# Gate logits of a hybrid encoder layer as 2x2 block products of seven half-size products each

## The chip, the cores and the metric

One core of one Trainium2 chip runs the whole program. The metric is the device time of one execution in microseconds (us). Three runs of the kernel before gave 1637.2, 1637.41 and 1639.66 us, median 1637.41. A difference of about 0.2% (3.3 us) is what a measurement of this kernel can tell from no change.

## The reference

One encoder layer is applied to 64 + 2048 = 2112 tokens of width 1024. The tokens go through an RMSNorm, and then through one projection whose columns feed two mixers and two gates. What matters here is the end of the layer:

```python
p = rms_norm(x, norm_g) @ w_in            # (T, 1024) @ (1024, 5376)
aq, ak, av, ag, bq, bfg, bi, bg, ma, mb = split_projection(p)   # ma, mb: 1024 columns each
...                                        # attn_o: windowed attention, rec_o: gated recurrence, 4 heads
ya = (attn_o * silu(ag)) @ w_ba            # 512 -> 1024
rn = rec_o * rsqrt(mean(rec_o * rec_o, axis=-1) + EPS) * g_norm
yb = (rn * silu(bg)) @ w_bb                # 512 -> 1024
merged = sigmoid(ma) * ya + sigmoid(mb) * yb
return x + merged @ w_o                    # then a final RMSNorm
```

The gate logits `ma` and `mb` are two plain 1024 x 1024 products on the normed tokens. All arrays are float32.

## The kernel before

The 2112 tokens are worked in three groups of T = 704 (11 chunks of 64). The first two groups are two passes of a loop, the third is written out after it. In a group everything lies channel-first: 128 channels on the partitions, tokens along the free axis, in two halves (`SUBS`) of 320 and 384 tokens.

To keep float32 accuracy, each operand is split into a high part (`x_hi`, `w_hi`) and the rest (`x_lo`, `w_lo`), both fp32r, and each product is three matmuls (`three_pass`, L964 to L966: hi·hi, lo·hi, hi·lo). A projection block is 128 output channels: 8 input tiles x 3 passes x 2 token halves = 48 matmuls. There are 42 of these in a group: `ak`, `av`, `aq0..3`, four heads of `bf`, `bq`, `bi`, `bg`, `ag0..3`, and eight each of `ma` and `mb`.

A weight block of 512 KB comes by one DMA into `w_raw` (SP, L366), ScalarE copies it to `w_hi` (`high`, L465), GpSimd subtracts and overwrites it with `w_lo` (`low`, L434). Four slots rotate, so blocks are prepared one to two ahead of their use.

The order of work is one list per group (`steps`), and every engine walks this list in order and does its own part of each step; semaphores tie the engines together. A `proj` step is PE's product of a block half into one of the PSUM banks 0, 1, 2, used in rotation; the `evac` step is the reading of it by ScalarE and VectorE. Between them lie the attention and recurrence steps. At the end of a group the list goes:

- `ag0..ag3`, eight halves n = 0..7. Each eviction is a sigmoid on ScalarE into `raw` (L560) and four VectorE instructions (L807 reads PSUM and frees the bank, L812, and the split L731, L732 into `ga_hi`, `ga_lo`). Between the halves stand the recurrence of the last head (h = 3): `kend_t`, `v_t`, `scores_b`, `update`, `read_out` (PE L1121, L1125) and `sum_sq` (PE L1136, which needs `sq_lo` of VectorE, L909), and after n = 4 VectorE's `finish` of head 2 (reciprocal L916, L917, L919, L731, L732). `finish` of head 3 follows ag3.
- for j = 0..7: `ma`j, `mb`j, `ya`j, `yb`j, two halves each, all in the rotation of banks 0, 1, 2. ScalarE takes the sigmoids into `sig_a`, `sig_b` (L646), VectorE multiplies them with `ya`, `yb` (L926, L933), adds (L937) and splits the sum into `m_hi`, `m_lo`. The weights of `ya` and `yb` come as one block `wab`j.
- the output projection `out` (L1154 to L1156), residual and final norm, with the fetch and the norm of the next group's tokens inside it.

## Time and profile before

| | |
|---|---|
| median of three runs | 1637.41 us |
| span of the profiled execution | 1637.8 us, its own time |
| PE busy | 1568.5 us (96%) |
| DVE (VectorE) busy | 905.0 us (55%) |
| ACT (ScalarE) busy | 578.5 us (35%) |
| POOL (GpSimd) busy | 444.5 us (27%) |
| mean granted TensorE clock | 0.988 of full |
| HBM traffic | 75 GB/s over the span |

PE is TensorE's matmuls, PEld its weight loads, which run beside them. A row of the timeline gives the start and the length of an instruction in us, its engine, its line in the kernel, output and inputs, and in brackets the engine's idle time before it and who ended it. The drawn length of a matmul is longer than its share of the stream; the distance from one start to the next is what a matmul costs. DVE, ACT and POOL each work their own list strictly in order.

### The profile page before, as it was taken

The numbers are of one execution on the slowest core, as the hardware profiler recorded it, in microseconds if no ns is written. First come the engines' busy times: TensorE is split into PE (matmuls) and PEld (weight loads), VectorE is DVE, ScalarE is ACT, GpSimd is POOL, SyncE is SP. The second block draws the span as 40 slices with busy tenths as digits, with TensorE's granted clock in tenths as the row PEclk, the third lists the DMA queues.
The fourth block names the chain that finished last, engine by engine and source line by source line (L and its number), as shares of the span: only waits on it lengthen the run. The fifth ranks groups of instructions, "written<-read, shape, count | busy, mean of one in ns | idle before, by whom it ended". The sixth has DMA issues, their size and how long they took to land.

```text
span 1637.8 us, 24796 instructions
## 1 busy us (share of the span) xinstructions
PE 1568.5 (96%) x9651; PEld 1467.3 (90%) x9651; DVE 905.0 (55%) x1306; ACT 578.5 (35%) x1118; POOL 444.5 (27%) x190
## 2 busy tenths in 40 slices
PE   4999999999999899999999999999999999999997
PEld 3988899999996698989999999779988999999975
DVE  7667887812237356878782222745687868222123
ACT  5255443321223334555331212343455533121212
POOL 3321122232324222212213332423221222333320
PEclk9999999999999999999999999999999999999998
DMA  4211111222243422111112222523111111222231
...
DMA packets 44855, 124.35 MB, mean 76 GB/s; under 512 B 6208, under 2 KB 17216, under 8 KB 44736
## 3 DMA queue, kind: packets, MB, share of 16 engines
...
## 4 chain that ended last, share of the span: by engine, by line
PE 87%; DVE 9%; issue 2%; ACT 1%; DMA 0%; DVEq 0%; SPq 0%; ACTq 0%
PE bank L964 22%; PE bank L966 22%; PE bank L965 22%; PE bank L1154 4%; PE bank L1156 4%; PE bank L1155 4%; DVE rs L916 2%; PE bank L1125 1%; PE bank L1051 1%; PE bank L1107 1%; PE bank L1069 1%; PE bank L1083 1%; PE bank L1121 1%; DVE x_raw L700 1%; PE bank L1093 1%
## 5 line engine op out<-in xcount | busy, mean ns | idle before, releaser
L434 POOL TENSOR_TENSOR w_lo<-w_raw,w_hi 128x1024 fp32r<-128x1024 f32 x174 | 423.5, 2436 | 1151.8 <-ACT w_hi L465 1151.8
L964 PE MATMUL bank<-x_hi,w_hi 128*128 128x320 f32 (+1 forms) x2016 | 662.5, 329 | 9.5 <-issue 6.0
L966 PE MATMUL bank<-x_hi,w_lo 128*128 128x320 f32 (+1 forms) x2016 | 653.0, 324 | 0.0
L965 PE MATMUL bank<-x_lo,w_hi 128*128 128x320 f32 (+1 forms) x2016 | 652.7, 324 | 0.0
L964 PEld LDWEIGHTS bank<-x_hi,w_hi 128*128 128x128 f32 x2016 | 382.1, 190 | 18.9 <-issue 9.0
L965 PEld LDWEIGHTS bank<-x_lo,w_hi 128*128 128x128 f32 x2016 | 382.2, 190 | 0.1
L966 PEld LDWEIGHTS bank<-x_hi,w_lo 128*128 128x128 f32 x2016 | 381.7, 189 | 0.0
L465 ACT ACTIVATE w_hi<-w_raw 128x1024 fp32r<-128x1024 f32 x174 | 182.8, 1054 | 166.0 <-DMA w_raw<-in_w 158.6
L926 DVE TENSOR_TENSOR sig_a<-sig_a,bank 128x320 f32<-128x320 f32 (+1 forms) x48 | 25.0, 521 | 343.1 <-PE bank L966 343.1
L1154 PE MATMUL bank<-w_hi,m_hi 128*128 128x512 f32 (+1 forms) x288 | 116.4, 404 | 3.8 <-issue 3.5
L1156 PE MATMUL bank<-w_hi,m_lo 128*128 128x512 f32 (+1 forms) x288 | 113.8, 395 | 0.0
L1155 PE MATMUL bank<-w_lo,m_hi 128*128 128x512 f32 (+1 forms) x288 | 113.7, 395 | 0.0
L646 ACT ACTIVATE sig_a<-bank 128x320 f32<-128x320 f32 (+1 forms) x48 | 22.2, 463 | 200.7 <-PE bank L966 194.8
L947 DVE TENSOR_TENSOR res<-res,bank 128x512 f32<-128x512 f32 (+1 forms) x36 | 24.7, 686 | 111.1 <-PE bank L1156 111.1
L1154 PEld LDWEIGHTS bank<-w_hi,m_hi 128*128 128x128 f32 (+1 forms) x288 | 51.5, 179 | 25.5 <-issue 11.9
L585 ACT ACTIVATE probs<-bank,nmax 128x128 f32<-128x128 f32 x132 | 46.8, 367 | 70.9 <-DVE sarg L846 70.8
L1156 PEld LDWEIGHTS bank<-w_hi,m_lo 128*128 128x128 f32 (+1 forms) x288 | 51.5, 179 | 15.7
L646 ACT ACTIVATE sig_b<-bank 128x320 f32<-128x320 f32 (+1 forms) x48 | 22.2, 462 | 121.2 <-PE bank L966 121.2
L1155 PEld LDWEIGHTS bank<-w_lo,m_hi 128*128 128x128 f32 (+1 forms) x288 | 51.5, 179 | 15.0
L966 PE MATMUL bank<-gb_hi,w_lo 128*128 128x320 f32 (+1 forms) x192 | 62.0, 323 | 0.0
L966 PE MATMUL bank<-ga_hi,w_lo 128*128 128x320 f32 (+1 forms) x192 | 62.0, 323 | 0.0
L965 PE MATMUL bank<-ga_lo,w_hi 128*128 128x320 f32 (+1 forms) x192 | 61.9, 322 | 0.0
...
## 6 DMA issues: line engine op xcount, KB each, us to landing
w_raw<-in_w SPq DMA_DIRECT2D x174, 512.0 KB, 3.6
res<-in_x SPq DMA_DIRECT2D x15, 512.0 KB, 8.2
out_y<-res SPq DMA_DIRECT2D x15, 512.0 KB, 3.6
...
```

The source lines that it names most:

```text
L434: pool.tensor_tensor(w_lo[s][:], w_raw[s][:], w_hi[s][:].bitcast(F32), ALU.subtract).then_inc(w_split, 1)
L465: act.activation(w_hi[s][:], w_raw[s][:], ACT.Copy).then_inc(w_high, 1)
L585: e = act.activation(probs[:, k, i, :], pb[3 + i // 2][:, (i % 2) * P:(i % 2 + 1) * P], ACT.Exp, scale=ATTN_SCALE, bias=nmax[:, k, i:i + 1 ...
L646: act.activation(dst[:, lo:hi], pb[bank][:, 0:hi - lo], ACT.Sigmoid).then_inc(read[bank], 1)
L916: link(dve.reciprocal(rs[:], rs[:]))
L926: dve.tensor_tensor(sig_a[:, lo:hi], sig_a[:, lo:hi], pb[bank][:, 0:hi - lo], ALU.mult).then_inc(read[bank], 1)
L964: pe.matmul(out, w_h, m_h, start=first, stop=False)
L965: pe.matmul(out, w_h, m_l, start=False, stop=False)
L966: return pe.matmul(out, w_l, m_h, start=False, stop=last_of_bank)
L1154: pe.matmul(pb[bank][0:n, :], mh, wh[:, cols], start=(kt == 0), stop=False)
L1155: pe.matmul(pb[bank][0:n, :], mh, wl[:, cols], start=False, stop=False)
L1156: ins = pe.matmul(pb[bank][0:n, :], ml, wh[:, cols], start=False, stop=(kt == KT - 1))
```

## The change

The blocks of a group are reordered to: 26 plain blocks (`PLAIN`, ak to ag3), 16 gate blocks, 8 `wab` blocks, 8 `wo` blocks. The gates no longer use blocks of 48 matmuls. The 1024 input channels are cut in two halves, the 704 tokens in two halves of HT = 352, and the gate columns are taken as pairs of 128-channel blocks: each pair is a 2x2 block product, made of seven half-size products (`OPS`: a11, a22, a12, s3, s2, s1, s4) instead of eight. A half-size product is 4 input tiles x 3 passes = 12 matmuls of 352 columns.

For this, per group, three sums of token quarters are made (`t_mix`, with `x_hi + x_lo` put together again by GpSimd as `x_back`, split on ScalarE as `t_high` and on GpSimd), and one quarter is replaced in place (`t_last`). Per pair, four sums of weight quarters are made by VectorE (`prep`), in one raw buffer `raw_1`, `raw_2` filled by four DMAs of 256 KB. `w_hi` and `w_lo` of three of the slots become a ring of six half blocks, prepared five products ahead. VectorE puts the seven products together from PSUM (`take`), ScalarE takes sigmoids into `sig`, which holds both gates for all channels and overlays the recurrence's buffers. a11 and a12 accumulate in bank 0, s1 and s4 in bank 4, a22, s3, s2 have banks 1, 2, 3.

`read_out` and `sum_sq` of head 3 move behind the products 1 and 6, `finish` of head 3 behind product 8. `ya` and `yb` follow as a stage of their own. The rope tables are loaded at the end of the group before, `fgain` once in each group.

The core of the diff:

```diff
+PAIRS = len(GATES) // 2
+OPS = []
+for pair in range(PAIRS):
+    OPS += [("a11", pair)] + [("s4", pair - 1)] * (pair > 0)
+    OPS += [(n, pair) for n in ("a22", "a12", "s3", "s2", "s1")]
+OPS.append(("s4", PAIRS - 1))
+OP_BANK = {"a11": 0, "a12": 0, "a22": 1, "s3": 2, "s2": 3, "s1": 4, "s4": 4}
+RING, AHEAD = 6, 5
...
     gates = [(f"ag{j}", s) for j in range(A_GROUP) for s in range(2)]
     for n, half in enumerate(gates):
-        parts = [("evac", *half)], recurrence(n, B_HEADS - 1)
+        parts = [("evac", *half)], recurrence(n, B_HEADS - 1) if n < 4 else []
         out += [("proj", *half)] + (parts[1] + parts[0] if n == 1 else parts[0] + parts[1])
-        if n == 4:
-            out.append(("finish", B_HEADS - 2, 0))
-    out.append(("finish", B_HEADS - 1, 0))
+        out += {1: [("t_mix", 0, 0)], 2: [("t_mix", 1, 0)], 3: [("t_high", 0, 0)], 4: [("finish", B_HEADS - 2, 0)],
+                5: [("prep", 0, 0), ("prep", 1, 0)], 7: [("prep", 2, 0), ("prep", 3, 0)]}.get(n, [])
+    out += [("t_last", 0, 0), ("prep", 4, 0)]
+    for n in range(NO):
+        out += [("prep", n + AHEAD, 0)] * (n + AHEAD < NO) + [("prod", n, 0)]
+        out += {1: recurrence(5, B_HEADS - 1), 6: recurrence(7, B_HEADS - 1), 8: [("finish", B_HEADS - 1, 0)],
+                NO - 3: [("fetch", 0, 0)], NO - 1: [("fetch", 1, 0), ("refill", 0, 0)]}.get(n, [])
     for j in range(MERGES):
-        out += [(n, j, s) for n in ("ma", "mb", "ya", "yb") for s in range(2)]
+        out += [(n, j, s) for n in ("ya", "yb") for s in range(2)]
...                                                        # SP: the four loads of a pair
+        def load_pair(g, p, last):
...
+                sp.wait_ge(s_made, 4 * (PAIRS * g + p))
+            sp.dma_start(raw_1[:, 0:4, :], w[b, :, 0:4, :]).then_inc(raw_in[0], 16)
+            sp.dma_start(raw_2[:, 4:8, :], w[b + 1, :, 4:8, :]).then_inc(raw_in[3], 16)
+            if p:
+                sp.wait_ge(w_split, split_count(g, OP["s1", p - 1]))
+            sp.dma_start(raw_2[:, 0:4, :], w[b + 1, :, 0:4, :]).then_inc(raw_in[2], 16)
+            if p:
+                sp.wait_ge(w_split, split_count(g, OP["s4", p - 1]))
+            sp.dma_start(raw_1[:, 4:8, :], w[b, :, 4:8, :]).then_inc(raw_in[1], 16)
...                                                        # POOL
+                if b == NP - 4:
+                    wait_read(pool, g, last, ("attend", NCH - 1, 0), 6)
+                    pool.wait_ge(windows_out, 16 * 4 * (g + 1))
+                    pool.wait_ge(f_used, START + B_HEADS * (g + 1))
+                    x_back(t_sum[:, 2], 1, 1)
+                    x_back(t_top[:, 0], 0, 1)
+                if b == NP - 3:
+                    x_back(t_top[:, 1], 0, 0)
+                    x_back(t_sum[:, 1], 1, 0)
+            for n in range(NO):
+                if n == 2:
+                    for i, q in enumerate((0, 1, 2)):
+                        pool.wait_ge(t_high, 4 * g + i + 1)
+                        pool.tensor_tensor(t_lo[:, q], t_sum[:, q], t_hi[:, q].bitcast(F32),
+                                           ALU.subtract).then_inc(t_split, 1)
+                op_low(g, n)
...                                                        # ACT
+                elif kind == "prod":
...
+                    if op == "a11":
+                        wait_full(act, g, last, step, bank)
...
+                        act.activation(u_sum[:, p % 2, :], pb[bank][:, 0:HT], ACT.Copy).then_inc(read[bank], 1)
...                                                        # DVE
+                elif kind == "t_mix" and a == 0:
+                    dve.wait_ge(t_back, 4 * g + 3)
+                    dve.tensor_tensor(t_one[:], t_top[:, 0], t_top[:, 1], ALU.subtract).then_inc(t_made, 1)
+                    dve.tensor_tensor(t_sum[:, 0], t_sum[:, 2], t_top[:, 0], ALU.subtract).then_inc(t_made, 1)
...
+                elif kind == "t_last":
+                    dve.wait_ge(t_high, 4 * g + 4)
+                    dve.tensor_tensor(x_lo[:, 0:4, HT:T], t_one[:], x_hi[:, 0:4, HT:T].bitcast(F32),
+                                      ALU.subtract).then_inc(t_one_low, 1)
...
+                    if op == "s2":
+                        wait_read(dve, g, last, ("prod", OP["a11", p], 0), 0)
+                        take(u, u, "s2")
+                        take(v_sum[:], u, "s3")
+                        take(sig[:, br, j + 1, 0:HT], v_sum[:], "a22")
+                    elif op == "s1":
+                        take(sig[:, br, j + 1, HT:T], v_sum[:], "s1")
+                    else:
+                        take(sig[:, br, j, HT:T], u, "s4")
...                                                        # PE
+                elif kind == "prod":
...
+                    pe.wait_ge(w_split, split_count(g, a))
+                    if p == 0 and op in ("s3", "a22", "s2"):
+                        pe.wait_ge(t_split, 3 * g + {"s3": 1, "a22": 2, "s2": 3}[op])
...
+                    wait_bank_free(pe, g, last, step, bank)
+                    for k in range(4):
+                        ins = three_pass(pb[bank][:, 0:HT], w_hi[half][:, row + k, :], w_lo[half][:, row + k, :],
+                                         *x_side(op, k), k == 0 and op not in ("a12", "s4"), k == 3,
+                                         skip_group_check=True)
+                    ins.then_inc(full[bank], 1)
```

## Rows read from the trace of the kernel before

**Rows 1.** The page: the span, part 1, and part 4's shares by engine.

```profile
span 1637.8 us, 24796 instructions
PE 1568.5 (96%) x9651; PEld 1467.3 (90%) x9651; DVE 905.0 (55%) x1306; ACT 578.5 (35%) x1118; POOL 444.5 (27%) x190
...
PE 87%; DVE 9%; issue 2%; ACT 1%; DMA 0%; DVEq 0%; SPq 0%; ACTq 0%
```

**Rows 2.** Timeline of PE in the gate stage: start, length, instruction.

```profile
374.36 0.34 PE L964 MATMUL bank<-x_hi,w_hi 128*128 128x384 f32 x1
...
378.55 0.31 PE L964 MATMUL bank<-x_hi,w_hi 128*128 128x320 f32 x1
...
382.06 0.34 PE L964 MATMUL bank<-x_hi,w_hi 128*128 128x384 f32 x1
```

**Rows 3.** Groups by line and shape: count, busy us, mean ns of one, idle before.

```profile
L465 ACT ACTIVATE w_hi<-w_raw 128x1024 fp32r<-128x1024 f32 x174 | 182.8, 1054 | 166.0 <-DMA w_raw<-in_w 158.6 <-issue 7.4
L732 DVE TENSOR_TENSOR m_lo<-sig_a,m_hi 128x384 fp32r<-128x384 f32 x24 | 13.4, 558 | 0.8
L732 DVE TENSOR_TENSOR gb_lo<-ob,gb_hi 128x704 fp32r<-128x704 f32 x12 | 10.7, 892 | 0.4
```

**Rows 4.** Timeline of DVE and of POOL in the second x preparation, 498 to 505 us.

```profile
498.89 7.74 DVE L700 SCALAR_TENSOR_TENSOR x_raw<-x_raw,gain,x_acc 128x320 f32<-128x320 f32 x4
...
502.33 1.90 POOL L347 TENSOR_TENSOR x_acc<-x_acc,x_sq 128x768 f32<-128x768 f32 x1 [0.16 <-POOL x_acc L347]
```

**Rows 5.** Timeline of DVE, 245 to 305 us: last keys, ag0 to ag3.

```profile
245.25 1.62 DVE L820 TENSOR_TENSOR_SCAN rev<-f,end_one 128x704 f32<-128x704 f32 x1 [0.30 <-DVE carry_s L887]
...
253.32 2.95 DVE L909 TENSOR_TENSOR sq_lo<-sq,sq_hi 128x704 fp32r<-128x704 f32 x1 [0.15 <-DVE rev L825]
...
272.99 0.48 DVE L807 TENSOR_TENSOR raw<-bank,raw 128x320 f32<-128x320 f32 x1
...
276.11 0.22 DVE L871 COPY_PREDICATED sc_t<-caus,bank 64x64 f32<-64x64 int32 x1
...
281.77 0.22 DVE L880 COPY st<-carry_s 128x128 f32<-128x128 f32 x1
...
287.29 0.49 DVE L807 TENSOR_TENSOR raw<-bank,raw 128x320 f32<-128x320 f32 x1 [0.22 <-DVE carry_s L887]
...
289.27 4.55 DVE L916 RECIPROCAL rs<-rs 128x704 f32<-128x704 f32 x1
...
297.13 0.55 DVE L807 TENSOR_TENSOR raw<-bank,raw 128x384 f32<-128x384 f32 x1
...
304.41 0.55 DVE L807 TENSOR_TENSOR raw<-bank,raw 128x384 f32<-128x384 f32 x1
```

**Rows 6.** Timeline of POOL, the weight block that stands beside `sq_lo`.

```profile
253.12 2.41 POOL L434 TENSOR_TENSOR w_lo<-w_raw,w_hi 128x1024 fp32r<-128x1024 f32 x1 [12.44 <-ACT w_hi L465]
```

**Rows 7.** Timeline of PE, 257 to 302 us: end of head 2, ag3, start of the gates.

```profile
257.87 0.39 PE L1136 MATMUL bank<-sq_hi,ones_r 128*128 128x512 f32 x1
...
276.92 1.60 PE L1107 MATMUL bank<-v_tok,kend_tok 64*128 64x128 f32 x22
...
287.20 1.15 PE L1121 MATMUL bank<-sc_t,v_tok 128*128 128x128 f32 x8 [0.79 <-DVEq L900]
...
291.34 0.39 PE L964 MATMUL bank<-x_hi,w_hi 128*128 128x320 f32 x1
...
300.72 0.50 PE L1136 MATMUL bank<-sq_hi,ones_r 128*128 128x512 f32 x1 [1.45 <-DVE sq_lo L909]
...
301.48 0.33 PE L964 MATMUL bank<-x_hi,w_hi 128*128 128x320 f32 x1
```

**Rows 8.** Page part 6: weight loads, KB each, median us to landing.

```profile
w_raw<-in_w SPq DMA_DIRECT2D x174, 512.0 KB, 3.6
```

**Rows 9.** Timeline of PE at its longest wait inside a group.

```profile
188.44 2.67 PE L1107 MATMUL bank<-v_tok,kend_tok 64*128 64x128 f32 x22 [3.61 <-DVE sc_t L871]
```

**Rows 10.** Windows: busy us of PE, PEld, DVE, ACT, POOL; then PEclk, DMA, GB/s.

```profile
190.00:192.00 2.00, 2.00 (x14) 1.78 (x12) 1.25 (x6) 0.00 (x0) 0.00 (x0) 0.50 0.03 8
```

More of the change, by code:

```diff
@@ L68, in nth_in_slot, with unit, op_unit, place @@
+SLOT |= {BLOCK[f"wo{i // 4}{i % 4}"]: i % SLOTS for i in range(KT)}
+def unit(b):
+    return b if b < NP else b - 2 * PAIRS + NO
+def op_unit(n):
+    return NP + n
+def place(n):
+    return RING_SLOT[n % RING // 2], n % 2
+def older(b):
+    had = [c for c in SLOT if SLOT[c] == SLOT[b]]
+    return (had[had.index(b) - 1], 0) if had[0] != b else (had[-1], 1)
 def nth_in_slot(b):
-    return sum(SLOT[c] == SLOT[b] for c in range(b))
+    return sum(SLOT[c] == SLOT[b] for c in SLOT if c < b)
 FIRST = 3
-PER_SLOT = [sum(s == k for s in SLOT) for k in range(SLOTS)]
+PER_SLOT = [sum(s == k for s in SLOT.values()) for k in range(SLOTS)]
@@ L328, in last_step_of, with wait_op_done, wait_ring, ring_half @@
         n = BLOCKS[b]
[L329 to L333 removed]
+        return ("yb", int(n[3:]), 1) if n.startswith("wab") else ("proj", n, 1)
+    def wait_op_done(eng, g, last, n):
+        step = ("prod", n, 0)
+        wait_full(eng, g, last, step, bank_of(last, step))
+    def wait_ring(eng, g, last, n):
+        if n >= RING:
+            wait_op_done(eng, g, last, n - RING)
+        else:
+            step = ("proj", PLAIN[NP - 3 + n // 2], 1)
+            wait_full(eng, g, last, step, bank_of(last, step))
+    def ring_half(tiles, n):
+        s, h = place(n)
+        return tiles[s][:, 4 * h:4 * h + 4, :]
+    def op_source(n):
+        return {"a11": raw_1[:, 0:4, :], "a12": raw_1[:, 4:8, :], "a22": raw_2[:, 4:8, :], "s1": raw_2[:, 0:4, :],
+                "s4": raw_1[:, 4:8, :]}.get(OPS[n][0], ring_half(w_raw, n))
+    def split_count(g, n):
+        return UNITS * g + op_unit(n) + 1
     def groups(eng, body):
@@ L464, in high, with op_high @@
             act.wait_ge(w_landed[s], 16 * (PER_SLOT[s] * g + nth_in_slot(b) + 1))
+            if BLOCKS[b] == "wab0":
+                act.wait_ge(w_split, split_count(g, NO - 1))
             act.activation(w_hi[s][:], w_raw[s][:], ACT.Copy).then_inc(w_high, 1)
+        def op_high(g, last, n):
+            op, p = OPS[n]
+            wait_ring(act, g, last, n)
+            if op in ("a11", "a12", "a22"):
+                act.wait_ge(raw_in[{"a11": 0, "a12": 1, "a22": 3}[op]], 16 * (PAIRS * g + p + 1))
+            else:
+                act.wait_ge(s_made, 4 * (PAIRS * g + p) + (1 if op == "s3" else 4))
+            act.activation(ring_half(w_hi, n), op_source(n), ACT.Copy).then_inc(w_high, 1)
         def prepare_x(step, g, gn, last):
@@ L513, in ahead @@
                 b = BLOCK[n] + 2
-                if b < NB:
+                if b < NP or BLOCK[n] >= NP and b < NB:
                     if b >= FIRST:
                         high(g, b)
-                elif not last:
+                elif b >= NB and not last:
                     high(g + 1, b - NB)
@@ L923, in body @@
                     lo, hi = sub(s)
+                    v = sig[:, 0, a, lo:hi]
                     wait_full(dve, g, last, step, bank)
-                    wait_read(dve, g, last, ("ma", a, s), bank_of(last, ("ma", a, s)))
-                    dve.tensor_tensor(sig_a[:, lo:hi], sig_a[:, lo:hi], pb[bank][:, 0:hi - lo],
-                                      ALU.mult).then_inc(read[bank], 1)
+                    if a % 2 == 0 and s == 0:
+                        n = sum(o[0] in ("s2", "s1", "s4") for o in OPS[:OP["s4", PAIRS // 2 + a // 2] + 1])
+                        dve.wait_ge(gates_made, 3 * PAIRS * g + n)
+                    dve.tensor_tensor(v, v, pb[bank][:, 0:hi - lo], ALU.mult).then_inc(read[bank], 1)
                 elif kind == "yb":
@@ L961, in _, with three_pass, x_side @@
     def _(pe):
-        def three_pass(out, w_h, w_l, m_h, m_l, first, last_of_bank):
-            pe.matmul(out, w_h, m_h, start=first, stop=False)
-            pe.matmul(out, w_h, m_l, start=False, stop=False)
-            return pe.matmul(out, w_l, m_h, start=False, stop=last_of_bank)
+        def three_pass(out, w_h, w_l, m_h, m_l, first, last_of_bank, **more):
+            pe.matmul(out, w_h, m_h, start=first, stop=False, **more)
+            pe.matmul(out, w_h, m_l, start=False, stop=False, **more)
+            return pe.matmul(out, w_l, m_h, start=False, stop=last_of_bank, **more)
+        def x_side(op, k):
+            old = {"a11": (0, 0), "a12": (4, 0), "s1": (0, HT), "s4": (4, HT)}
+            if op in old:
+                k0, t0 = old[op]
+                return [t[:, k0 + k, t0:t0 + HT] for t in (x_hi, x_lo)]
+            q = {"s3": 0, "a22": 1, "s2": 2}[op]
+            return [t[:, q, k, :] for t in (t_hi, t_lo)]
         def prepare_x(step, g, gn, last):
```

273 lines of the change are left out of this document (192 added, 81 removed).

## The prediction

> **What bounds the kernel now.** I read the page's busy shares first: PE is busy 96% of the span and the chain that ended last runs 87% over PE; the next engine, DVE, is at 55% [rows 1]. So a matmul taken away shortens the span by its place in PE's stream, unless a wait takes that place. The second view is the timeline of the gate stage, for the price of a matmul: from 378.55 to 382.06 stand 24 matmuls of 320 columns, 146 ns each, and from 374.36 to 378.55 stand 24 of 384 columns, 174.6 ns each [rows 2]. The price follows the columns, so one of 352 costs 160.4 ns. The third view is the stretch from 245 to 305 us on DVE, POOL and PE, just ahead of the gates. A mean hides it: DVE works there with hardly a pause and reaches the last `ag` half at 304.41, when PE is already in the gates since 301.48 [rows 5, 7]. That costs nothing before, since three banks rotate and PE takes two other banks first.
>
> **The change part by part.** All times are on the clock of the profiled execution, in group 0; the other two groups are taken as equal.
>
> *Removed.* The gates were 16 blocks x 48 = 768 matmuls in a group, and become 8 pairs x 7 x 12 = 672. 96 x 160.4 ns = 15.4 us per group. PE's waits of 0.79 and 1.45 us ahead of `read_out` and `sum_sq` [rows 7] belong to the stretch that I work anew below, up to the same point.
>
> *Prices of what is added.* Two-input instructions on DVE cost 0.558 us at 384 and 0.892 at 704 elements [rows 3], 1.04 ns an element more: 0.69 at 512 (a weight sum), 1.63 at 1408 (`t_mix`, `t_last`). A `take` has one input in PSUM like L807, 0.48 at 320 [rows 5], so 0.52 at 352. POOL's 1024 elements cost 2.41 [rows 6]: 1.2 for a half block, 3.3 for `x_back` and `t_lo` (by the 1.90 at 768 of rows 4 it would be 3.5; I take 3.3, the same instruction). ACT's 1024 cost 1.05 [rows 3]: 0.53 for a half block, 1.45 for 1408, 0.5 for a 352-column eviction. A 256 KB load lies between half of the 3.6 us of a 512 KB load and all of it [rows 8]; I take 2.7.
>
> *DVE beside POOL.* `sq_lo` starts at 253.32 and takes 2.95 us, while POOL works from 253.12 to 255.53; alone the same shape takes 0.89 [rows 3, 5, 6]. It ends 0.74 after POOL. In the x preparation, where POOL's instructions follow each other at 0.16 us, four L700 take 7.74 us, one for each POOL instruction of about 1.9 [rows 4]. L807 with its PSUM input, and the reciprocal, are not longer in any of these rows. So a DVE instruction with SBUF inputs that meets POOL at work ends about 0.75 us after POOL's instruction, and gets one turn per POOL instruction. The change puts 7 x 3.3 = 23 us of new POOL work into this stretch. The Trainium skill, "SBUF — State Buffer", section "SBUF: two separate sides", speaks against the change here: the port pair that both engines use is an exclusive lock for the whole instruction, not a shared bandwidth. The rows agree; by that rule the sum is the forecast's, without it the first rival's.
>
> *x_back.* The scan ends at 246.9 [rows 5], which frees POOL: `x_back` to 253.5, the ag1 block to 255.9, `x_back` to 262.5. Three DVE instructions up to `sq_lo` get one turn each: ends at 254.2, 256.7, 260.0, instead of 256.27. PE wants `sq_lo` at 257.87 [rows 7]: it waits 2.1, and what follows moves by 2.1.
>
> *t_mix.* DVE begins ag1's first half at 272.99 before, now at 272.99 + 2.1 + 3.3 (`t_mix` 0) = 278.4. From there to the end of `scores_b` it takes 3.34 (272.99 to 276.33, the end of `sc_t`) [rows 5]: 281.7. PE's `update` needs that and wanted to start at 276.92 + 2.1: it waits 2.7. PE then needs 1.5 for the update and 15.4 for ag2 and ag3: done at 298.6. DVE goes on: `t_mix` 1 3.3, ag1's second half 2.0 (as 287.29 to 289.27), update 5.3 (281.77 to 287.07, which is 287.29 less its idle time of 0.22), ag2's first half 2.0, reciprocal 4.55 [rows 5]: 298.9. POOL meanwhile has two half blocks (ACT prepares the first after ag2 on PE, 291) and then three `t_lo`, 294.5 to 304.4. The rest of `finish` of head 2, 3.3 us alone (289.27 to 297.13 is 7.9 with the reciprocal), gets one turn per `t_lo`: 306.7. ag2 and ag3, two halves of 2.0, and the PSUM read of the last, 0.6: 311.3.
>
> *The first product.* a11 is put into bank 0, and the last `ag` half lies in bank 0 (the 52nd product of the rotation). So PE, ready at 298.6, waits until 311.3. This is the term that decides. Then a11 and a22 3.85, `read_out` 4.14 (287.20 to 291.34) [rows 7]: PE wants a12 at 319.3. a12 needs ACT's copy of a11, and ACT stands in its list behind: rest of the ag eviction on DVE 1.5, sum 0.7, ACT 0.53, `t_last` 1.45 on ACT and 1.63 on DVE, three sums 2.1, two half blocks 1.06, the copy 0.5 = 9.5, some 0.5 for the hops: 321.3. PE waits 2.
>
> *finish of head 3.* From 321.3, five products, `sum_sq` 0.7 (300.72 to 301.48) and five more bring s2 of pair 1 to 341.3. DVE begins `finish` when ACT has the root, about 337 (behind the copy of a11 of pair 1, two table loads aside), and needs 7.9 plus one turn behind POOL: 346. Then three takes, a sum, a take, 2.8 with hops 3: 349. PE wants bank 4 for s4 at 341.3 + 3.85 = 345.1: it waits 4. By then 14 products are done, 27 us. Without any wait, from where the kernel before starts the gates with `read_out` and `sum_sq` done, they would be done at 301.48 + 27 = 328.5. The stretch loses 20.5.
>
> *Pairs 2 to 7.* A pair takes PE 13.5. DVE has 4 x 0.69 + 5 x 0.52 = 5.4, POOL 7 x 1.2 = 8.4, ACT 7 x 0.53 + 5 x 0.5 = 6.2. The tight places: bank 4 (three takes, a sum, a take: 2.8 against 3.85) and bank 0 (three sums, ACT 1.0 more: 5.9 against 7.7). One meeting with POOL fits into each, so I take 0. The raw buffer is loaded again once its sums are made, with 10 us to PE's use; 2.7 or 3.6 makes no difference.
>
> *End of the stage.* s4 of the last pair follows s1 at once in bank 4: a take late, 0.6. `wab0` is prepared behind ACT's sigmoid of s2: three takes 1.7, sigmoid 0.5, 1.05, POOL 2.4 = 5.7 after s2, where PE has 4.4: 1.3. Together 2. In the branch stage POOL has 2.4 and DVE about 5 per block of 7.7; hidden. `fgain` and the tables lie in SP's list ahead of `wab4`, which has 30 us; hidden, and if not, ya of block 4 waits.
>
> *Clock.* After a PE wait of 3.61 us the granted clock is 0.50 for the next 2 us and more [rows 9, 10], the lower of its two levels. After the wait of 12.7 that is swallowed by the wait for a12; after the wait of 4 it costs about 1.6.
>
> **Sum.** Per group -15.4 + 20.5 + 2 + 1.6 = +8.7; three groups +26. The profiled execution spans 1637.8, which is 0.4 above the median, so 1637.4 + 26 = 1663 us. Bounds: with no wait of DVE for POOL in the new places, `sq_lo`'s 2.1 and the 4.5 of the `t_lo` turns (306.7 against 298.9 + 3.3) fall out of the list, and 1 in `finish`: the stretch loses 12.9. With a POOL instruction met in each of the places that have room now, rival 3.
>
> **The rivals.**
>
> *1. DVE does not wait for POOL there.* -15.4 + 12.9 + 2 = -0.5 per group: 1636, no change. For it: which instructions meet is a matter of a microsecond. Against: 23 us of new POOL work in a stretch of 60.
>
> *2. PE is not held at a11.* The place is bank 0. If DVE reaches the last ag half by the time that PE ends it, the wait of 12.7 goes: 8.7 - 12.7 = -4 per group, 1625; and if `finish` of head 3 is then covered as well, only the waits at the end are left: -15.4 - 2.2 + 2, 1591. This is the other side, and it decides from a wait below 4 us on. For it: DVE is busy 55% only [rows 1]. Against: that share is an average; in this stretch DVE is 5 us behind PE already before (304.41 against PE's 299), 6.5 us of `t_mix` go into its list and 4.9 us of PE work go out of PE's, so even without POOL a11 waits some 8.
>
> *3. Every pair waits as well.* If the sums of a pair meet POOL beyond the room, by one half block of 1.2 us, 21 pairs bring 25 more: 1688. For it: POOL at 62% of a pair. Against: the room above.
>
> **How the numbers follow.** Forecast 0.60 (1641 to 1682 by itself), rival 1 0.13, rival 2 0.20, rival 3 0.07. About 0.2% (3.3 us) is what a measurement here tells from no change. Rival 2 and 0.05 of rival 1 are faster: 0.25; the rest of rival 1 and the edge of the forecast lie within 0.2%: 0.09; slower: 0.66. The range leaves out the lower half of rival 2 and the far part of rival 3: 1612 to 1690.
>
> **What would show it.** In PE's waits: one of 8 to 13 us ahead of a11 of pair 0 in every group, put down to DVE's PSUM read of the last ag half; one of 2 ahead of a12, put down to ACT; one of 3 to 5 ahead of s4 of pair 1, behind DVE's takes; and 672 x 3 = 2016 gate matmuls of 352 columns, 160 ns apart, in place of 768 x 3 = 2304. The three `t_lo` should stretch DVE's TENSOR_TENSORs to about 3 us. The forecast is wrong if a11 starts less than 4 us after ag3 ends on PE, or if PE waits in every pair.

## The result, and the profile after

The changed kernel takes 1686.3 us (median of four runs, 1684.4 to 1687.7); the kernel before took 1637.3 on the same chip. The ratio is 1.029, with a 95% interval of 1.0276 to 1.0304: slower by 49 us, where 26 were forecast. The likeliest case came in by its mechanism, 23 us larger than its sum and 4 us above the 1641 to 1682 given to it by itself.

The page after, as in [rows 1] (the span, part 1):

```profile
span 1685.9 us, 25519 instructions
PE 1545.8 (92%) x9363; PEld 1438.2 (85%) x9363; DVE 1097.8 (65%) x1543; ACT 646.8 (38%) x1274; POOL 627.5 (37%) x331
```

PE has 288 matmuls less, and is busy 22.7 us less, not 3 x 15.4 = 46.2. It is idle for 140.1 us instead of 69.3. So the time has two parts: 70.8 us of new waits, and 23.5 us by which the matmuls that stayed are longer than forecast. The first part has names in the view of the waits by engine (the rows of PE that bear on it; which line waited for which; us in total, times, longest):

```profile
PE bank L1211 <- DVE raw L988: 41.2, 3, 14.1
PE bank L1378 <- DVE sc_t L1052: 18.2, 6, 3.6
PE bank L1211 <- DVE sig L1149: 15.8, 6, 4.7
...
PE bank L1407 <- DVE sq_lo L1090: 5.7, 2, 2.9
...
PE bank L1211 <- ACT u_sum L817: 2.5, 9, 0.4
```

The first is a11 of pair 0, in each of the three groups, behind DVE's PSUM read of the last `ag` half. The second was 10.6 us in three waits before, and has one more of 2.5 in each group (`update` of head 3). The third is s4: 4.64 in pair 1, 0.61 in pair 7. PE waits for `sq_lo`, ahead of the square sum of head 2, in two groups of the three. On the timeline of PE in group 0 these places are (start, length, instruction; the idle time before it in brackets):

```profile
262.37 0.51 PE L1407 MATMUL bank<-sq_hi,ones_r 128*128 128x512 f32 x1 [2.87 <-DVE sq_lo L1090]
...
285.69 1.86 PE L1378 MATMUL bank<-v_tok,kend_tok 64*128 64x128 f32 x22 [2.53 <-DVE sc_t L1052]
...
318.01 0.66 PE L1211 MATMUL bank<-x_hi,w_hi 128*128 128x352 f32 x1 [13.64 <-DVE raw L988]
...
321.38 0.32 PE L1211 MATMUL bank<-t_hi,w_hi 128*128 128x352 f32 x1
...
327.47 0.43 PE L1211 MATMUL bank<-x_hi,w_hi 128*128 128x352 f32 x1
...
356.58 0.66 PE L1211 MATMUL bank<-x_hi,w_hi 128*128 128x352 f32 x1 [4.64 <-DVE sig L1149]
...
361.73 0.43 PE L1213 MATMUL bank<-t_hi,w_lo 128*128 128x352 f32 x1
...
399.77 0.32 PE L1211 MATMUL bank<-x_hi,w_hi 128*128 128x352 f32 x1
...
401.68 0.32 PE L1211 MATMUL bank<-t_hi,w_hi 128*128 128x352 f32 x1
...
440.30 0.43 PE L1211 MATMUL bank<-x_hi,w_hi 128*128 128x352 f32 x1 [0.61 <-DVE sig L1149]
```

The rows at 318.01, 321.38 and 327.47 are the starts of a11, a22 and a12 of pair 0; those at 356.58 and 440.30 are s4 of pairs 1 and 7. The rows at 399.77 and 401.68 show the steady state: 12 matmuls of 352 columns in 1.91 us, 159 ns each, where 160.4 was worked out from [rows 2]. The rows at 318.01 and 321.38 show the second part of the loss: a11's 12 matmuls take 3.37 us instead of 1.92. Behind 356.58, the 17 steps from start to start up to 361.73 take 5.15 us instead of 2.7. Two windows of these stretches (busy us of PE, PEld, DVE, ACT, POOL; then PEclk, DMA, GB/s) give the reason, TensorE's lower level, as in [rows 10]:

```profile
316.00:320.00 4.00, 1.99 (x7) 1.99 (x8) 3.86 (x7) 0.00 (x0) 1.14 (x1) 0.50 0.00 0
358.00:362.00 4.00, 4.00 (x16) 4.00 (x14) 2.03 (x3) 1.89 (x4) 1.89 (x3) 0.51 0.29 100
```

What DVE did while a11 waited answers to the second half of [rows 5], and POOL's row to [rows 6]:

```profile
298.21 4.55 DVE L1097 RECIPROCAL rs<-rs 128x704 f32<-128x704 f32 x1
302.79 1.85 DVE L1098 SCALAR_TENSOR_TENSOR ob<-ob,gain_b,rs 128x704 f32<-128x704 f32 x1
304.67 3.72 DVE L1100 TENSOR_TENSOR ob<-ob,gate_b 128x704 f32<-128x704 f32 x1
308.43 3.35 DVE L911 CAST gb_hi<-ob 128x704 fp32r<-128x704 f32 x1
311.82 0.89 DVE L912 TENSOR_TENSOR gb_lo<-ob,gb_hi 128x704 fp32r<-128x704 f32 x1
312.63 0.55 DVE L988 TENSOR_TENSOR raw<-bank,raw 128x384 f32<-128x384 f32 x1
...
317.41 0.54 DVE L988 TENSOR_TENSOR raw<-bank,raw 128x384 f32<-128x384 f32 x1
```

```profile
300.66 10.74 POOL L579 TENSOR_TENSOR t_lo<-t_sum,t_hi 128x1408 fp32r<-128x1408 f32 x3
```

`finish` of head 2 takes 14.4 us (298.21 to 312.63) instead of 7.9: from 302.8 to 311.8 three of its instructions, 0.95, 0.89 and 0.53 us long in the kernel before, each last until one of POOL's three `t_lo` is through (the row has the three merged; they take 3.2 to 3.8 us each). The last `ag` half is read at 317.41, and a11 starts 0.6 later.

### The profile page after: what moved, and what is told of

Its sections match the earlier page's. It is cut to its first block, busy times and chain, and to the rows that moved or that the text cites. A ratio compares the mean times of both kernels' runs of the same rounds, so it can differ in the third digit from the quotient of the medians.

```text
span 1685.9 us, 25519 instructions
## 1 busy us (share of the span) xinstructions
PE 1545.8 (92%) x9363; PEld 1438.2 (85%) x9363; DVE 1097.8 (65%) x1543; ACT 646.8 (38%) x1274; POOL 627.5 (37%) x331
## 4 chain that ended last, share of the span: by engine, by line
issue 40%; PE 31%; POOL 19%; DVE 7%; ACT 1%; DMA 1%; POOLq 0%; SPq 0%; ACTq 0%; DVEq 0%
POOL w_lo L549 9%; PE bank L1211 7%; POOL w_lo L554 7%; PE bank L1213 7%; PE bank L1212 7%; PE bank L1425 3%; PE bank L1426 3%; PE bank L1427 3%; POOL t_lo L579 1%; POOL t_sum L560 1%; DVE rs L1097 1%; POOL t_top L560 1%; DVE x_raw L880 1%; PE bank L1396 0%; PE bank L1322 0%
## 5 line engine op out<-in xcount | busy, mean ns | idle before, releaser
L1211 PE MATMUL bank<-x_hi,w_hi 128*128 128x320 f32 (+2 forms) x1632 | 549.0, 336 | 69.7 <-DVE raw L988 41.2
L549 POOL TENSOR_TENSOR w_lo<-w_raw,w_hi 128x1024 fp32r<-128x1024 f32 x126 | 308.3, 2452 | 788.3 <-ACT w_hi L614 788.3
L1213 PE MATMUL bank<-x_hi,w_lo 128*128 128x320 f32 (+2 forms) x1632 | 535.8, 328 | 0.0
L1212 PE MATMUL bank<-x_lo,w_hi 128*128 128x320 f32 (+2 forms) x1632 | 535.8, 328 | 0.0
L1213 PEld LDWEIGHTS bank<-x_hi,w_lo 128*128 128x128 f32 x1632 | 315.2, 193 | 0.0
L554 POOL TENSOR_TENSOR w_lo<-w_raw,w_hi 128x512 fp32r<-128x512 f32 x96 | 131.4, 1378 | 83.0 <-ACT w_hi L624 83.0
L554 POOL TENSOR_TENSOR w_lo<-raw,w_hi 128x512 fp32r<-128x512 f32 x72 | 96.3, 1348 | 129.2 <-ACT w_hi L624 128.9
L1212 PE MATMUL bank<-t_lo,w_hi 128*128 128x352 f32 x288 | 94.3, 327 | 0.0
L1211 PE MATMUL bank<-t_hi,w_hi 128*128 128x352 f32 x288 | 94.1, 327 | 0.0
L1213 PE MATMUL bank<-t_hi,w_lo 128*128 128x352 f32 x288 | 93.8, 326 | 0.0
L744 ACT ACTIVATE probs<-bank,nmax 128x128 f32<-128x128 f32 x132 | 46.8, 367 | 71.0 <-DVE sarg L1027 70.8
```

Of the source, the lines that this page charges most:

```text
L549: pool.tensor_tensor(w_lo[s][:], w_raw[s][:], w_hi[s][:].bitcast(F32), ALU.subtract).then_inc(w_split, 1)
L554: pool.tensor_tensor(ring_half(w_lo, n), op_source(n), ring_half(w_hi, n).bitcast(F32), ALU.subtract).then_inc(w_split, 1)
L744: e = act.activation(probs[:, k, i, :], pb[3 + i // 2][:, (i % 2) * P:(i % 2 + 1) * P], ACT.Exp, scale=ATTN_SCALE, bias=nmax[:, k, i:i + 1 ...
L1211: pe.matmul(out, w_h, m_h, start=first, stop=False, **more)
L1212: pe.matmul(out, w_h, m_l, start=False, stop=False, **more)
L1213: return pe.matmul(out, w_l, m_h, start=False, stop=last_of_bank, **more)
```

## The experiments

Three questions were open. What holds a11, `finish` of head 2 in DVE's list, POOL's `t_lo`, or the bank? What is the lower clock worth? And can the 15.4 us per group be had at all? Each run is compared with the kernel before on its own chip, 1637.6 to 1639.6 us there (1637.3 for the changed kernel), so a difference of 2 us between two rows of this table says nothing.

| run | us (median) | range | ratio to before, 95% | a11 waits (group 0) |
|---|---|---|---|---|
| changed kernel | 1686.3 | 1684.4-1687.7 | 1.0276-1.0304 | 13.64 |
| e1_banks | 1689.6 | 1688.0-1693.0 | 1.0302-1.0341 | 8.81, and 4.48 at a12 |
| e2_finish | 1669.4 | 1667.8-1673.4 | 1.0180-1.0219 | 10.06 |
| e3_finish3 | 1675.6 | 1670.3-1681.1 | 1.0216-1.0265 | 14.13 |
| e4_clock | 1688.5 | 1687.1-1692.5 | 1.0291-1.0333 | 2.52 behind 11.2 of filling |
| e5_back_dve | 1681.9 | 1677.2-1686.5 | 1.0238-1.0299 | 14.2 (longest) |
| e6_lo_dve | 1677.6 | 1676.4-1679.0 | 1.0222-1.0259 | 7.08 |
| e7_lo_finish | 1659.2 | 1655.5-1660.7 | 1.0102-1.0142 | 1.25 |
| e8_all | 1659.7 | 1657.0-1662.3 | 1.0109-1.0146 | 1.25 |
| e9_order | 1642.7 | 1638.5-1646.7 | 1.0007-1.0028 | 1.25 |
| e10_late_mix | 1625.4 | 1624.2-1630.9 | 0.9909-0.9936 | 4.93 |
| e11_act_order | 1686.8 | 1680.6-1690.3 | 1.0257-1.0298 | 13.6 (longest) |
| e12_pool_recip | 1623.8 | 1619.8-1627.9 | 0.9893-0.9929 | 3.33 |

### Is it the bank?

```diff
-OP_BANK = {"a11": 0, "a12": 0, "a22": 1, "s3": 2, ...}
+OP_BANK = {"a11": 1, "a12": 1, "a22": 2, "s3": 0, ...}
```

> a11 and a12 are put into PSUM bank 1, a22 into bank 2 and s3 into bank 0; nothing else changes. Theory A (DVE's list in order, with finish(2) ahead of the last four ag halves, holds the start of the pairs): a11 can start at once, but a22 then waits for the read of ag3's first half (about 315 us instead of 318 for a11), and a12 waits for ScalarE's copy of a11, which stands behind the last gated half, whatever the bank. The wait of 13.6 us in group 0 splits into one of 8 to 10 ahead of a22 and one of 0 to 3 ahead of a12; 2 to 6 us less in a group, 1668 to 1680. Theory B (the choice of the bank that the last ag half also uses is the cause): the wait goes, 10 to 15 us less in a group, 1641 to 1656.

PE's timeline of this kernel (same columns) shows the wait split, 8.81 at a11 and 4.48 at a12, 13.3 us together; below it the DVE row that a11 waits for:

```profile
310.19 0.66 PE L1211 MATMUL bank<-x_hi,w_hi 128*128 128x352 f32 x1 [8.81 <-DVE raw L988]
...
324.44 0.66 PE L1211 MATMUL bank<-x_hi,w_hi 128*128 128x352 f32 x1 [4.48 <-ACT u_sum L817]
```

```profile
309.58 0.55 DVE L988 TENSOR_TENSOR raw<-bank,raw 128x384 f32<-128x384 f32 x1
```

I had expected a11 to start at once and a22 to wait. But bank 1 held the second half of ag2, the first that DVE reads behind `finish` of head 2, so a11 itself still waits, and a22 follows it without a wait. a11 starts 27.5 us behind `update` (310.19 - 282.65) instead of 32.3 (318.01 - 285.69). The time did not fall, and even the 2 to 6 us that I allowed did not come: a12 starts 41.8 us behind the `update` in both kernels (324.44 - 282.65 here, 327.47 - 285.69 in the changed one). The bank decides which of DVE's reads a11 waits for; a12 comes no sooner for it. A bank that no `ag` half uses was not tried; a12's wait for ACT in this run speaks against a gain by that alone.

### DVE's list: finish moved

In e3_finish3 only `finish` of head 3 goes, in e2_finish both:

```diff
-        4: [("finish", B_HEADS - 2, 0)],                       # ag stage (e2 alone)
-out += {1: recurrence(5, 3), 6: recurrence(7, 3), 8: [("finish", 3, 0)], ...
+out += {7: [("finish", 2, 1)], 14: [("finish", 2, 2)],         # e2 alone
+        15: recurrence(5, 3), 17: recurrence(7, 3),            # e2 alone; e3 keeps 1 and 6
+        21: [("finish", 3, 1)], 28: [("finish", 3, 2)], ...
```

> Only finish(3) is moved: its first part after operation 21, its second after 28 (ScalarE's wait for it from pair 4 to pair 5); finish(2) stays in the ag stage. Theory A: a11's wait stays at 13 to 14.5; the wait at s4(1) (4.6 us) goes, and the slow matmuls behind it (5 us at half rate, about 2.5 lost) as well: 6 to 7.5 us less in a group, 1664 to 1669. If the slow matmuls there have another cause than that wait, only 4.6 goes: 1672 or 1673. Rival (preparation of pair 1 is late for itself, not for finish(3)): no change, 1684 to 1688.

> DVE's finish is split in two (reciprocal and first product; second product and high/low split). Those of head 2 go from the ag stage into the idle time of DVE in pairs 1 and 2 (after operations 7 and 14), the read-out of head 3 after operation 15, its square sum after 17, and finish(3) after operations 21 and 28; ScalarE's wait for it goes from pair 4 to pair 5. Theory A (DVE's list holds a11 and then s4(1), and the clock falls after each of the two waits): a11's wait falls from 13.6 to under 2, that at s4(1) (4.6) goes, and so do the two stretches at the half clock (1.5 and 2.5 lost): 18 to 23 us less in a group, 1617 to 1632, under the kernel before. Theory C (DVE and POOL slowing each other is what is paid, wherever the finish stands): the finish parts take 10 us or more beside POOL's half blocks in every pair, the preparation of the next pair comes late, and PE waits 4 us in each of four pairs: at most 8 us less in a group, 1662 to 1680.

e3_finish3 did what was expected at its place: no wait at s4 of pair 1 is left (1.54 us came back at a12 of pair 1, behind ACT's copy), and the profiled execution spans 1668.5, 17 us less than the changed kernel. Its four runs spread over 11 us, so that the median (-11, where 17 to 22 were expected) bears out the sign and not the split into wait and clock.

e2_finish missed, and this was the turning point. With `finish` of head 2 out of the stage a11 still waits 10.06 us. DVE's timeline in the same place:

```profile
299.64 0.55 DVE L990 TENSOR_TENSOR raw<-bank,raw 128x384 f32<-128x384 f32 x1
300.22 3.01 DVE L995 TENSOR_TENSOR raw<-raw,attn_o 128x384 f32<-128x384 f32 x1
303.27 3.19 DVE L913 CAST ga_hi<-raw 128x384 fp32r<-128x384 f32 x1
306.49 3.38 DVE L914 TENSOR_TENSOR ga_lo<-raw,ga_hi 128x384 fp32r<-128x384 f32 x1
```

```profile
299.33 10.13 POOL L581 TENSOR_TENSOR t_lo<-t_sum,t_hi 128x1408 fp32r<-128x1408 f32 x3
```

Three instructions of an `ag` half, 0.36 to 0.56 us each in other halves, now take one `t_lo` each. Theory A (DVE's list alone) falls: whatever stands on DVE there with its inputs in SBUF waits for POOL. The instruction that reads PSUM, L990, stays at 0.55 while `t_lo` runs. The time lies in Theory C's range, but the waits of 4 us in four pairs that it asks for are not there: behind a12 of pair 0 no wait in the pairs is above 0.6.

### t_lo off POOL, with and without finish

```diff
-pool.tensor_tensor(t_lo[:, q], t_sum[:, q], t_hi[:, q].bitcast(F32), ALU.subtract).then_inc(t_split, 1)
+dve.tensor_tensor(t_lo[:, a], t_sum[:, a], t_hi[:, a].bitcast(F32), ALU.subtract).then_inc(t_split, 1)
+        # steps: t_low 1 behind the last ag half, t_low 0 behind prep 3, t_low 2 behind prep 4
```

> Only the three t_lo subtractions go from POOL to DVE: one behind the last ag half, one behind the first difference of weights, one behind the sums of pair 0 (TensorE waits for them in that order). finish(2) stays in the ag stage. Theory A2 (it is POOL's t_lo of 10.7 us that stretches whatever DVE has in its list there, finish(2) or the ag halves): the products and the cast of finish(2) take 0.9 us each instead of 1.9 to 3.7, finish(2) ends at 306 instead of 312.6; a11's wait falls from 13.6 to 6 or 7, some 1 to 2 us come back as a wait for t_lo at a22: 5 to 8 us less in a group, 1662 to 1671. Theory A (the list of DVE alone, whoever runs beside it): finish(2) keeps its 14.4 us, and three more operations of 1.6 us come ahead of pair 0's preparation: 1686 to 1700.

> The finishes moved as in e2_finish, and t_lo moved to DVE as in e6_lo_dve. Theory A2: of the two things that fill 298 to 312 us on DVE (finish(2) itself, and t_lo on POOL) either alone keeps a11 waiting, as 10.1 us of 13.6 stayed in e2_finish; with both gone DVE is through its ag halves at about 305 and a11 waits under 2, a22 up to 2 for t_lo. 6 to 10 us less in a group than e2_finish (1669): 1639 to 1651. Theory A (only finish): like e2_finish or slower by the 4.9 us of t_lo on DVE, 1669 to 1684.

DVE in e6_lo_dve, the same `finish`; POOL has two half blocks beside the reciprocal and rests from 302.3 to 310.9 us:

```profile
299.77 4.54 DVE L1092 RECIPROCAL rs<-rs 128x704 f32<-128x704 f32 x1
304.35 0.95 DVE L1093 SCALAR_TENSOR_TENSOR ob<-ob,gain_b,rs 128x704 f32<-128x704 f32 x1
305.33 0.89 DVE L1095 TENSOR_TENSOR ob<-ob,gate_b 128x704 f32<-128x704 f32 x1
306.26 0.53 DVE L906 CAST gb_hi<-ob 128x704 fp32r<-128x704 f32 x1
```

The products and the cast are back at 0.95, 0.89 and 0.53, against 1.85, 3.72 and 3.35; the reciprocal is 4.54 either way. So a11's wait has been measured four ways: 13.64 with both, 10.06 without `finish`, 7.08 without POOL's `t_lo`, 1.25 without either. Theory A2 holds: each alone is enough to hold a11, because they lie side by side. The Trainium skill, "SBUF — State Buffer", section "SBUF: two separate sides", calls the port pair of these engines an exclusive lock for a whole instruction; one DVE instruction per `t_lo`, whatever its own length, agrees with it.

The times came out above what was expected (1677.6 for 1662 to 1671, 1659.2 for 1639 to 1651), and e7_lo_finish shows why on PE:

```profile
304.75 0.43 PE L1215 MATMUL bank<-x_hi,w_hi 128*128 128x352 f32 x1 [1.25 <-DVE raw L985]
...
309.06 0.57 PE L1215 MATMUL bank<-t_hi,w_hi 128*128 128x352 f32 x1 [2.11 <-DVE t_lo L1115]
...
317.42 0.66 PE L1215 MATMUL bank<-x_hi,w_hi 128*128 128x352 f32 x1 [4.63 <-ACT u_sum L814]
```

The wait went from a11 to a12, which needs ACT's copy of a11, and ACT's timeline has it behind something else:

```profile
315.87 1.15 ACT L621 ACTIVATE w_hi<-w_raw 128x512 fp32r<-128x512 f32 x2 [4.40 <-DVE raw L1141]
316.92 0.44 ACT L814 ACTIVATE u_sum<-bank 128x352 f32<-128x352 f32 x1
```

a11 was done at 306.9; its copy runs at 316.92, because ACT's list has the high part of s2's weights ahead of it, and that waits for DVE's sums. This was there all along and hidden: in the changed kernel the read-out of head 3 fills the time between a22 and a12, and ACT's copy ends there (326.97 + 0.45) just as PE gets to a12 (327.47):

```profile
326.97 0.45 ACT L817 ACTIVATE u_sum<-bank 128x352 f32<-128x352 f32 x1
```

### ACT's list

```diff
-out += [("prep", n + AHEAD, 0)] * (n + AHEAD < NO) + [("prod", n, 0)]
+prep = [("prep", n + AHEAD, 0)] * (n + AHEAD < NO)
+if n == 0:                                                                       # e9_order alone
+    prep = [("prep", 4, 0), ("t_low", 2, 0), ("t_last", 1, 0)] + prep            # e9_order alone
+out += [("prod", n, 0)] + prep if OPS[n][0] == "a11" else prep + [("prod", n, 0)]
```

> e7_lo_finish with one thing more: ScalarE's copy of each a11 product stands ahead of the preparation of the operation five places on instead of behind it, and in pair 0 DVE makes the sums of weights ahead of t_lo's last third and of x_lo's last part. Theory A3 (a12 waits for ScalarE's list: the copy of a11 stands behind a preparation that waits for DVE's sums): the wait of 5.2 us at a12 of pair 0 goes, of which 2 to 4 come back at s2 of pair 0, whose low part POOL has at 318 to 319 us; the delays of 0.3 to 0.7 at a12 in pairs 4 to 7 go; 5 to 9 us less in a group than e7_lo_finish (1659): 1632 to 1644. Rival (those delays are the accumulation into a bank just read, not the list): 1655 to 1662.

> The changed kernel with ScalarE's copy of each a11 product ahead of the preparation of the operation five places on, and nothing else. Theory A3: in pairs 1 to 7 a12's delays of 0.3 to 0.7 us go (2 us in a group); in pair 0 nothing, as the read-out of head 3 stands between a11 and a12 there and ends when the copy is done; 1 to 3 us less in a group, 1677 to 1684. Rival (accumulation into a bank just read costs it): 1684 to 1688.

On top of e7_lo_finish, and together with the new order of DVE's list in pair 0, it is worth 16.5 us, 5.5 in a group: the wait at a12 is gone, one of 0.80 at s2 has come. No run separates the two. On the changed kernel alone ACT's new order is worth nothing that shows (1686.8), though the delays at a12 of the later pairs are gone from its trace as well: from a11's start to that of the last s4 the three groups take 1.7, 1.3 and 2.9 us less. The time is the rival's, the trace is theory A3's. The same trace loses 4.9 us outside the gates, where nothing was changed. In group 1, behind a wait of 2.4 us for `q_rot` that both traces have, the granted clock is 0.50 from 644 to 648 us and 0.66 from there to 652 in this trace, and 1.00 in that of the changed kernel, which costs about 3 us; most of the rest stands behind two waits in group 2. e11_act_order, then the changed kernel:

```profile
648.00:652.00 4.00, 4.00 (x18) 4.00 (x17) 0.00 (x0) 1.50 (x6) 2.38 (x1) 0.66 0.00 0
```

```profile
648.00:652.00 4.00, 4.00 (x25) 4.00 (x24) 1.33 (x5) 2.55 (x10) 0.88 (x1) 1.00 0.00 0
```

So what the clock does behind a wait that the edit left alone hides a gain of this size; the five runs of this kernel spread over 10 us.

### x_back, and the order of the mixing

```diff
-if b == NP - 4: ... x_back(...)                 # POOL
+if n >= 30: out.append(("back", n - 30, 0))     # DVE, behind the halves of bg3
```

> Only the four sums that give x back (x_back, 128x1408 each) go from POOL to DVE, into its idle time behind the two halves of bg3. Theory A2 (POOL's two-input subtractions and sums stretch DVE's two-input work that runs at the same time; here x_back stretches inv, rev and sq_lo of 245 to 262 us from 0.9 to about 3 us each): inv, rev and sq_lo return to 0.9 us, the wait at head 2's square sum falls from 2.9 to under 0.5, the slow matmuls behind it go; a11's wait stays within 1 us of 13.6; 3 to 5 us less in a group, 1671 to 1677. Rival (DVE has no room: four times 1.6 us more put its ag halves late, and a11 with them): 1684 to 1700.

> As e7_lo_finish, and x_back on DVE as in e5_back_dve, with everything that follows from it earlier: the mixing of the quarters behind the first two ag halves instead of the second and third, its high parts behind the third, its low parts behind the fifth, seventh and eighth. POOL does nothing but the low parts of weights. Theory A2: the waits at head 2's square sum (2.9) and the update (2.5) go with their slow matmuls, a11 and s4(1) wait under 1.5 each; what is left is 15.4 us less of products, against 2 us at the end of stage 2 and 2 to 4 us of waits at a12: 20 to 26 us less in a group than the changed kernel, 1608 to 1626, under the kernel before. Rival (DVE is full in the ag stage: 16 us of halves, 18 of the quarters, the recurrence): a11 still waits 5 or more, 1630 to 1650.

> e9_order with x_back on DVE (as in e5_back_dve) and the mixing of the quarters behind the update of head 3 (behind the fourth and fifth half of ag), the high parts behind the seventh. Theory A2 with DVE's list: the waits at the square sum (2.9) and at the update (2.5, 6.1 in e8_all) go, some 3 us of slow matmuls with them; 4 to 6 us come back at a11 and a22, since DVE has 22 us of work between the update and a11 and TensorE reaches a11 in 18: 1 to 5 us less in a group than e9_order, 1620 to 1640. Rival (DVE's backlog comes back in full at a11): as e9_order or up to 3 us more in a group.

> e10_late_mix with the first two of the four sums that give x back on POOL again, where they start beside DVE's reciprocal (inv, 4.5 us, which was 4.53 us in the kernel before too, beside POOL's work or not); the other two on DVE behind the first half of bg3, the first mixing behind the second half, the second mixing behind the update, the high parts behind the sixth ag half. Theory A2 with its exception (a reciprocal on DVE and a two-input operation on POOL do not stretch each other): the first sum costs nothing (inv's reciprocal stays at 4.5 us, the sum at 3.2), the second stretches inv and rev by 1 to 2 us in all; DVE reaches the last ag half 3 us sooner, a11's wait falls from 4.9 to 1 to 2.5 and the slow matmuls behind it (3 us of loss) to under 1.5: 2 to 5 us less in a group than e10_late_mix (1625), 1610 to 1620. Rival (what POOL takes beside the reciprocal it takes from DVE's products behind it in full): inv, rev and sq_lo at 2 to 3 us again, a wait of 2 or more at the square sum of head 2: 1622 to 1632.

e5_back_dve removes the wait at head 2's square sum, as expected, but is worth 4 us, not 9 to 15, and the intervals of the two ratios overlap: a11's wait grew by 0.4 in a group (42.5 in three for 41.2), and the matmuls behind it lose 2.4 to the lower level in group 0 instead of 1.45. So part of what DVE took over came back at its next deadline. In e8_all, above both ranges, the rival was half right: DVE is too full where the mixing stands ahead of `scores_b`, but the price shows at `update` (6.06 instead of 2.53) and at a12 (7.00), not at a11. e10_late_mix moves the mixing behind the update and keeps ACT's new order: no wait at the square sum, none at `update`, 4.93 at a11, 1.13 at s2. At 1625.4 us it is 0.8% under the kernel before, the first version in which the smaller number of products shows. The window from 300 to 445 us, of the changed kernel and then of this one, has 121 more matmuls in the same time, at 0.99 of the clock instead of 0.93:

```profile
300.00:445.00 145.00, 124.11 (x745) 121.31 (x744) 83.05 (x99) 57.10 (x109) 86.83 (x60) 0.93 0.20 66
```

```profile
300.00:445.00 145.00, 141.19 (x866) 138.92 (x865) 97.11 (x120) 57.60 (x108) 88.28 (x58) 0.99 0.32 102
```

e12_pool_recip tests the exception to the lock. DVE, then POOL:

```profile
246.97 4.53 DVE L1008 RECIPROCAL inv<-prod 128x704 f32<-128x704 f32 x1
251.53 2.71 DVE L1010 TENSOR_TENSOR inv<-inv,keyb 128x704 f32<-128x704 f32 x1
254.27 2.98 DVE L1011 TENSOR_TENSOR rev<-rev,keyb 128x704 f32<-128x704 f32 x1
```

```profile
247.13 3.17 POOL L567 TENSOR_TENSOR t_sum<-x_hi,x_lo 128x1408 f32<-128x1408 f32 x1 [6.26 <-DVE rev L1006]
250.25 3.24 POOL L567 TENSOR_TENSOR t_top<-x_hi,x_lo 128x1408 f32<-128x1408 f32 x1
253.44 3.07 POOL L556 TENSOR_TENSOR w_lo<-w_raw,w_hi 128x1024 fp32r<-128x1024 f32 x1
```

The reciprocal keeps its 4.53 and the sum beside it its 3.17: neither delays the other. The second sum and the weight block cost `inv` and `rev` 1.8 and 2.1 us, twice what I had allowed. a11's wait fell to 3.33, not to 1 to 2.5, and the gain of 1.6 us lies within the spread of the two kernels; the time is in the rival's range.

### What the lower clock is worth

```diff
+for _ in range({("a11", 0): 70, ("s4", 1): 24}.get((op, p), 0)):
+    pe.matmul(pb[5][:, 0:HT], x_hi[:, 7, 0:P], x_hi[:, 7, 0:HT], start=True, stop=True)
```

> The changed kernel with matmuls added whose result nobody reads, into bank 5: 70 of 352 columns ahead of a11 and 24 ahead of s4 of the first pair, so that PE works through most of its two longest waits (70 x 0.16 = 11.2 of 13.6 us, 24 x 0.16 = 3.8 of 4.6). All waits stay. If the half clock after each wait is what the forecast lacked: the granted clock stays at 1.00 in both places, matmuls of a11 and s4(1) stand 0.16 us apart instead of 0.29, 3 to 5 us less in a group, 1671 to 1677. If the matmuls are slow there for another cause (weights, the banks), or what follows waits for other engines anyway: 1684 to 1688.

The clock did what was expected. The same two windows in e4_clock, and below them a11 and a12 of pair 0 and s4 of pair 7:

```profile
316.00:320.00 4.00, 2.59 (x16) 2.59 (x17) 3.43 (x6) 0.43 (x1) 0.54 (x1) 1.00 0.00 0
358.00:362.00 4.00, 3.97 (x25) 3.68 (x24) 1.89 (x3) 1.89 (x4) 1.89 (x3) 1.00 0.31 82
```

```profile
317.41 0.43 PE L1211 MATMUL bank<-x_hi,w_hi 128*128 128x352 f32 x1 [2.52 <-DVE raw L988]
...
326.86 0.66 PE L1211 MATMUL bank<-x_hi,w_hi 128*128 128x352 f32 x1 [1.28 <-ACT u_sum L817]
...
439.11 0.43 PE L1211 MATMUL bank<-x_hi,w_hi 128*128 128x352 f32 x1 [0.61 <-DVE sig L1149]
```

The time did not: 1688.5 us. Of the 4.0 us that a11 and s4 of pair 1 lose at the lower level, keeping it up returned 0.6 in group 0: from a11 to s4 of pair 7 stand 121.7 us (439.11 - 317.41) instead of 122.3 (440.30 - 318.01). In group 1 it is 0.9, and group 2 takes 1.0 more. What a11 gained came back in full as a wait of 1.28 at a12: a12 starts 9.45 us behind a11 here and 9.46 in the changed kernel. The rest went into the lower level behind that wait and into longer delays at the later a12 (0.3 to 0.8 each), both for ACT's copy. Here a PE that was slow right after it had waited was only early for its next wait.

## Why the prediction was right in kind, and short in size

Per group, forecast against group 0 of the trace after; the measured ones are gaps between starts on PE's timeline, less what the work ahead takes at full rate. The forecast's 20.5 of stretch loss stands as its five waits and what it set against them.

| step | forecast | measured |
|---|---|---|
| products removed | -15.4 | -15.4 (96 fewer, about 160 ns each) |
| `sq_lo` late | 2.1 | 3.0 |
| `sc_t` late | 2.7 | 2.6 |
| a11 | 12.7 | 13.8 |
| a12 behind ACT | 2.0, in pair 0 | 2.1: 0.1 in pair 0, 2.0 in later pairs |
| s4 of pair 1 | 4.0 | 4.8 |
| waits of before that end | -3.0 | -2.6 |
| end of the stage | 2.0 | 2.2 |
| lower clock | 1.6 | 7.1 |
| sum | +8.7 | +17.6 |

From the projection behind the last `attend` to the start of the output stage group 0 is 17.6 us longer than before (265.7 against 248.2), group 1 17.8 and group 2 13.6, which makes the 49. In group 2 the wait at the square sum of head 2 is missing, with the slow matmuls behind it: POOL gets its weight block there only at 1358.03 us, when `sq_lo` (1357.38) has begun, and `sq_lo` takes 0.89 us instead of the 3.62 of group 0. So which instructions meet was in this place a matter of a microsecond, as rival 1 had it, and three equal groups were an assumption that did not hold.

*Waits: right, but for a12.* The other waits stand where they were forecast, put down to the engine and the instruction that was named, from 0.1 us shorter to 1.1 longer. a12 of pair 0 does not wait in the changed kernel; ACT's copy was forecast to be done 10.0 us behind a11's start and is, at 9.4, just when PE comes. PE comes no sooner because a11 runs at the lower clock, which costs 1.45 us: e4_clock, which takes that away, has the wait (1.28). What the forecast put at nothing are the delays at a12 of pair 1 and pairs 4 to 7, 0.1 to 0.7 us each and 2.0 together; e11_act_order shows that they are ACT's list too. Behind s4 of pair 1 no gap is above 0.7 us up to the last s4 (0.9), so rival 3 (every pair waits because its sums meet POOL) is out, though its 1688 lies nearest. The DVE-POOL turns, the premise of it all, were confirmed by taking them away: `t_lo` off POOL returned 6.6 us of a11's wait where the bound had 4.5, and the 7.1 left answer to the "some 8 even without POOL" held against rival 2. (`x_back` is still POOL's in e6_lo_dve.) The price of a turn was too low: a half block takes POOL 1.35 to 1.38 us on average, not 1.2, and three `t_lo` 10.7, not 9.9. Nor does every DVE instruction end 0.75 us behind POOL's: the 704-element product of `finish` does, but the instructions of 0.36 to 0.56 us in e2_finish end 0.2 to 0.4 behind.

*Clock: too small.* The forecast took 1.6 us, for one wait out of four, and let the one at a11 be swallowed by a wait at a12, which e4_clock bears out. The trace has 1.45 at a11, 2.5 at s4 of pair 1, and 3.2 in two places that I had left out, behind the square sum and the update: both waits were in my list (2.1 and 2.7 us), and I did not ask what the clock does after them, though [rows 9, 10] showed it. That is 5.5 of the 8.9 us missing in group 0; the other 3.4 are the waits. Yet e4_clock limits what this means: these 7.1 us are where the time is seen, and holding the clock up at two of the four places returned 0.6 of the 4.0 us lost there.

*What was luck.* 1686 lies in the range of 1612 to 1690 only because the range was left open for rival 3, which did not happen. And the 2 us at a12 were small only because the read-out, which the change had moved between a22 and a12, covers ACT's list: in e7_lo_finish, without it there, ACT's copy runs 10 us behind the end of a11.

*Rival 2* (1625 once a11 is not held, 1591 with `finish` of head 3 covered as well) asked whether the change can win, and its prices were far too low: e7_lo_finish has a11's wait at 1.25 and none at s4 of pair 1, and takes 1659. There a22 (2.11) and a12 (4.63) wait in a11's place, and the waits at the square sum and the update stay. The change can win, at 1624 to 1625 us, but not by a11 alone: it took `finish`, `t_lo` and ACT's order together, and `x_back` and the mixing besides. Of the 46 us of products, 14 to 15 are then gained.
